# Up slabs of a hybrid trunk in four layouts: standing columns 8, 32 or 64 bytes apart, and tokens in reverse

### What is the reference?

```python
D_MODEL = 1024; SEQ = 512; DEPTH = 2; D_FF = 2816; FFN_CONV = 3

def conv_ffn(u, w_up, conv_w, conv_b, w_down):
    h = u @ w_up.astype(u.dtype)                  # (512, 1024) @ (1024, 5632)
    h = causal_depthwise_conv(h, conv_w, conv_b)
    gate, val = jnp.split(h, 2, axis=-1)
    return (jax.nn.silu(gate) * val) @ w_down.astype(u.dtype)

def reference(x, ...):
    for i in range(DEPTH):
        h = rms_norm(x, norm_mix_pre[i])
        mix = ssd_mixer(...) if i % 2 == 0 else pool_mixer(...)
        x = x + rms_norm(mix, norm_mix_post[i])
        f = conv_ffn(rms_norm(x, norm_ffn_pre[i]), ffn_w_up[i], ffn_conv_w[i], ffn_conv_b[i], ffn_w_down[i])
        x = x + rms_norm(f, norm_ffn_post[i])
    return x
```

### What was edited?

Of each layer's 22 up slabs, all but the first four are held in another order in w_hi and w_lo; the slab as loaded (raw) keeps its order. ACT writes and DVE reads and writes the split slab through the new order, and TensorE reads its standing columns in it: 2 elements apart ("block inside", layer 0, even slabs), 8 apart ("row inside", layer 1, even slabs) or 16 apart ("both inside", layer 1, odd slabs). For layer 0's odd slabs the order stays, and the 512 tokens are read from h_hi and h_lo, and written to the bank, from the last to the first. The last round of the loops of ACT and DVE is written out. The matmuls, their number and their values are the same.

```diff
+        def by_block(tile, form):
+            if form == "block inside":
+                return tile[:].rearrange("p (k n j) -> p k j n", k=DB, j=2)
+            if form == "row inside":
+                return tile[:].rearrange("p (j n k) -> p k j n", k=DB, j=2)
+            if form == "both inside":
+                return tile[:].rearrange("p (n k j) -> p k j n", k=DB, j=2)
+            return tile[:].rearrange("p (k j n) -> p k j n", k=DB, j=2)
...
+        FORMS = [("block inside", "tokens backward"), ("row inside", "both inside")]
+
+        def form_of(n, i=0):
+            if not isinstance(i, int):
+                n, i = n + 4, 0
+            for l in range(2):
+                if S_UP[l] + 4 <= n + 2 * i < S_DOWN[l]:
+                    return FORMS[l][n % 2]
+            return "plain"
...
-            act.activation(w_parts(n, i)[0][:], raw[n % 2][:], ACT.Copy).then_inc(hi_ready, 1)
+            form = form_of(n, i)
+            act.activation(by_block(w_parts(n, i)[0], form), by_block(raw[n % 2], "plain"),
+                           ACT.Copy).then_inc(hi_ready, 1)
...
-            hi, lo = w_parts(n, i)
-            dve.tensor_tensor(lo[:], raw[n % 2][:], hi[:].bitcast(F32), ALU.subtract).then_inc(lo_ready, 1)
+            form = form_of(n, i)
+            hi, lo = (by_block(t, form) for t in w_parts(n, i))
+            dve.tensor_tensor(lo, by_block(raw[n % 2], "plain"), hi.bitcast(F32), ALU.subtract).then_inc(lo_ready, 1)
...
-        def block_product(pe, dst, slot, j):
-            wh, wl, c = by_cols(w_hi[slot]), by_cols(w_lo[slot]), slice(j * P, (j + 1) * P)
+        def block_product(pe, dst, slot, j, form="plain"):
+            wh, wl = by_block(w_hi[slot], form), by_block(w_lo[slot], form)
+            ts = slice(None, None, -1) if form == "tokens backward" else slice(0, T)
             for k in range(DB):
-                mm = three_passes(pe, dst, wh[:, k, c], wl[:, k, c], h_hi[:, k, :], h_lo[:, k, :],
+                mm = three_passes(pe, dst[:, ts], wh[:, k, j, :], wl[:, k, j, :], h_hi[:, k, ts], h_lo[:, k, ts],
                                   k == 0, k == DB - 1)
...
-                    block_product(pe, bank[:, 4 + q, :], (S_UP[l] + s) % 2, j).then_inc(blk_done, 1)
+                    block_product(pe, bank[:, 4 + q, :], (S_UP[l] + s) % 2, j,
+                                  form_of(S_UP[l] + s, i)).then_inc(blk_done, 1)
...
-            with act.Fori(2, UP_SLABS // 2) as i:
+            with act.Fori(2, UP_SLABS // 2 - 1) as i:
                 up_act(act, 0, i)
+            up_act(act, 0, UP_SLABS // 2 - 1)
```

More of the change, by code:

```diff
@@ L1344, in _ @@
             up_act(act, 1, 1)
-            with act.Fori(2, UP_SLABS // 2) as i:
+            with act.Fori(2, UP_SLABS // 2 - 1) as i:
                 up_act(act, 1, i)
+            up_act(act, 1, UP_SLABS // 2 - 1)
             for s in range(1, DOWN_SLABS):
@@ L1420, in _ @@
             up_dve(dve, 0, 1)
-            with dve.Fori(2, UP_SLABS // 2) as i:
+            with dve.Fori(2, UP_SLABS // 2 - 1) as i:
                 up_dve(dve, 0, i)
+            up_dve(dve, 0, UP_SLABS // 2 - 1)
             for s in range(1, DOWN_SLABS - 1):
@@ L1459, in _ @@
             up_dve(dve, 1, 1)
-            with dve.Fori(2, UP_SLABS // 2) as i:
+            with dve.Fori(2, UP_SLABS // 2 - 1) as i:
                 up_dve(dve, 1, i)
+            up_dve(dve, 1, UP_SLABS // 2 - 1)
             for s in range(1, DOWN_SLABS):
```

### What does the profiler show before the change?

The page is one execution under the profiler, slowest core; times in us unless marked ns, Lnnn a source line. Parts: engine busy times, 40 slices in busy tenths (PEclk is TensorE's granted clock), DMA queues, the critical chain, the costliest instruction groups (busy, mean ns, idle before and its releaser), DMA issues.

```text
span 1175.3 us, 14741 instructions
## 1 busy us (share of the span) xinstructions
PE 1144.3 (97%) x5780; PEld 962.6 (82%) x5780; DVE 671.6 (57%) x766; ACT 522.4 (44%) x614; POOL 32.5 (3%) x87
## 2 busy tenths in 40 slices
PE   5999999999999999999999999999999999999997
PEld 5877888888788898888888888899888888888886
DVE  4567777878743666556556422387555565562124
ACT  5467676767522544434443311265443344341113
POOL 5000000000100000000000000000000000000000
PEclk9999999999999999999999999999999999999999
DMA  8142343433322413232233322511223323323221
GB/s 283 50 151 77 117 132 114 129 123 127 100 96 82 144 37 124 91 107 96 84 106 107 108 86 94 178 56 48 99 87 107 103 75 107 107 72 109 106 72 71
DMA packets 85227, 122.26 MB, mean 104 GB/s; under 512 B 4150, under 2 KB 71198, under 8 KB 85182
## 3 DMA queue, kind: packets, MB, share of 16 engines
q1 hardware_dynamic: 84592, 121.37, 31.3%
q10 hardware_dynamic: 590, 0.25, 0.1%
HBM read 119.44 MB, written 2.16 MB: 103 GB/s over the span
## 4 chain that ended last, share of the span: by engine, by line
PE 91%; DVE 5%; ACT 2%; DMA 1%; issue 0%; SPq 0%; DVEq 0%; ACTq 0%
PE bank L884 25%; PE bank L270 20%; PE bank L272 19%; PE bank L271 19%; PE bank L656 2%; PE bank L665 1%; DVE w_lo L267 1%; DMA raw<-in_ssd_w_in 1%; DVE stage L334 1%; DMA raw<-in_pool_w 1%; DVE xres L311 1%; PE bank L610 1%; PE bank L583 1%; DVE stage L306 1%; DVE tmp L390 1%; ACT w_hi L262 0%
## 5 line engine op out<-in xcount | busy, mean ns | idle before, releaser
L270 PE MATMUL bank<-h_hi,w_hi 128*128 128x512 f32 (+1 forms) x1024 | 392.7, 383 | 3.9 <-DVE h_lo L355 3.9
L272 PE MATMUL bank<-h_hi,w_lo 128*128 128x512 f32 (+1 forms) x1024 | 389.3, 380 | 0.0
L271 PE MATMUL bank<-h_lo,w_hi 128*128 128x512 f32 (+1 forms) x1024 | 389.1, 380 | 0.0
L267 DVE TENSOR_TENSOR w_lo<-raw,w_hi 128x2048 fp32r<-128x2048 f32 x91 | 208.5, 2291 | 223.9 <-ACT w_hi L262 223.6
L390 DVE SCALAR_TENSOR_TENSOR tmp<-bank,par,tmp 128x511 f32<-128x511 f32 (+2 forms) x248 | 185.4, 748 | 132.1 <-ACT tmp L381 119.3
L262 ACT ACTIVATE w_hi<-raw 128x2048 fp32r<-128x2048 f32 x91 | 173.4, 1906 | 169.4 <-PE bank L884 152.3
L270 PEld LDWEIGHTS bank<-h_hi,w_hi 128*128 128x128 f32 x1024 | 193.3, 189 | 41.6 <-DVE w_lo L267 3.3
L272 PEld LDWEIGHTS bank<-h_hi,w_lo 128*128 128x128 f32 x1024 | 193.3, 189 | 36.6
L271 PEld LDWEIGHTS bank<-h_lo,w_hi 128*128 128x128 f32 x1024 | 193.5, 189 | 35.1
L381 ACT ACTIVATE tmp<-bank,par 128x512 f32<-128x512 f32 x112 | 86.6, 773 | 265.0 <-PE bank L272 265.0
L884 PE MATMUL bank<-w_hi,act_hi 128*128 128x512 f32 x352 | 108.6, 390 | 0.2 <-DVE w_lo L267 0.2
(11 more groups left out here) (163 smaller groups left out, 1006.0 us busy)
## 6 DMA issues: line engine op xcount, KB each, us to landing
raw<-in_ffn_w_up SPq DMA_DIRECT2D x44, 1024.0 KB, 5.1
raw<-in_ffn_w_down SPq DMA_DIRECT2D x22, 1024.0 KB, 4.9
raw<-in_ssd_w_in SPq DMA_DIRECT2D x20, 1024.0 KB, 5.9
decay<-ac_dram SPq DMA_DIRECT2D x16, 512.0 KB, 3.9
raw<-in_ssd_w_out SPq DMA_DIRECT2D x8, 1024.0 KB, 4.9
from_start<-ac_dram SPq DMA_DIRECT2D x32, 128.0 KB, 3.8
xres<-in_x SPq DMA_DIRECT2D x4, 512.0 KB, 7.8
result<-xres SPq DMA_DIRECT2D x4, 512.0 KB, 2.6
```

Source lines behind the costliest of these rows:

```text
L267: dve.tensor_tensor(lo[:], raw[n % 2][:], hi[:].bitcast(F32), ALU.subtract).then_inc(lo_ready, 1)
L270: pe.matmul(dst, wh, xh, start=first, stop=False, **kw)
L271: pe.matmul(dst, wh, xl, start=False, stop=False, **kw)
L272: return pe.matmul(dst, wl, xh, start=False, stop=last, **kw)
```

### How fast was the old version?

| | before |
|---|---|
| median of 3 runs (lowest to highest) | 1176.93 us (1176.23 to 1177.95) |
| the profiled execution: time, span | 1177.03 us, 1175.3 us |
| TensorE busy (PE); weight loads (PEld) | 1144.3 us (97%); 962.6 us (82%) |
| DVE busy; ACT busy | 671.6 us (57%); 522.4 us (44%) |
| granted TensorE clock, mean | 0.996 |

### Did it help?

The kernel now needs 3.1% more time.

| | before | after |
|---|---|---|
| median (lowest to highest) | 1176.93 us (1176.23 to 1177.95) | 1212.45 us (1211.89 to 1214.87) |
| span of the profiled execution | 1175.3 us | 1210.7 us |
| PE busy; PEld busy | 1144.3; 962.6 us | 1168.4; 1011.4 us |
| DVE busy; ACT busy | 671.6; 522.4 us | 703.7; 560.0 us |

The medians lie 35.5 us apart: the kernel after is slower. The ratio on record is 1.0306, with a 95% interval of 1.0294 to 1.0319.

A forecast was written before the change was run, and what follows sets the result against it. The prediction took TensorE to bound the kernel where the change acts. Losses in splits, weight loads and moving stream were put at 0 + 0 + 0, giving 1177.0 us, range 1175 to 1212 us.

The forecast's parts named there:

- an element costs the same wherever it lies, for all four kinds: Likeliest case, for all four changed access orders: no extra time in splits, weight loads or token reads, 0 + 0 + 0, 1177 us.
- TensorE's full busy share: Up stage: TensorE busy for all of 190 us with 840 matmuls; the change removes and adds none, so nothing to gain.
- The small chance given to "faster": Whole kernel: chance 0.07 that the time falls by over 0.2%.
- The rival on the splits: 32 and 64 bytes: both splits double, 4.2 us more against 2.2 us of cover; about 1201 us; slower by over 0.2%: 0.41.
- The term for the weight loads: Layer 1's standing columns: put at 0; at half rate, 0.228 us against 0.226 us per matmul, 864 matmuls lose about 2 us.
- The moving stream: Layer 0's odd slabs, tokens backward: put at 0; nothing covers it; half pace would cost 98 us, held less likely.

### Why was the prediction wrong?

The forecast was no change, 1177 us, with 1175 to 1212 us as range; the time is 1212.45 us. The main cause is layer 1's strides of 32 and 64 bytes, worth 30.1 of the 35.5 us, and they act twice. With the strides in the splits alone the kernel took 1200.6 us, 24.0 us more than before, because ACT's split went from 1.90 to between 3.75 and 4.11 us and DVE's from 2.29 to between 3.81 and 4.13 us, and TensorE lost 2.7 us per pair of slabs waiting for the low parts. With the strides in TensorE's reads of its standing columns alone it took 1188.71 us, 12.1 us more: a load went from 0.19 to 0.33 us (32 bytes) and 0.30 us (64 bytes), and 24 matmuls took 5.88 and 5.68 us in place of 5.44 us, with no wait. With the other layer's two kinds alone (standing columns 8 bytes apart, tokens in reverse) it took 1183.25 us, 6.6 us more. The last round of the loops, written out by the same change, is not the cause: where a layer's slabs were left plain with that round written out, its up stage took 217.65 us, against 217.6 us before. ("More" is counted from 1176.63 us, the kernel before run beside these.)

- **The step that failed** was "an element costs the same wherever it lies, for all four kinds", chosen as the likeliest case. No row of the kernel before had a wide stride in these instructions, so nothing in it spoke for or against. The step was an assumption, and with it the terms of the sum for splits, weight loads and moving stream were all put at nothing. They measured 24.0 us, 12.1 us (layer 1's columns) and 3 us, and layer 0's 8-byte columns, in no term, another 3 us. All four kinds broke the assumption.
- **What TensorE's full busy share said** was right: it bounds the stage, and the change takes none of its work away, so there was nothing to win. The small chance given to "faster" fits that.
- **The rival on the splits** was right in mechanism and in its sum: doubled splits, 2.2 us of cover, about 2.7 us of waiting per pair, 1201 us; the strides in the splits alone gave 1200.6 us. The sum is closer than its terms. The prediction let the cover end at 513.3 us, where ACT sees the bank full, but in the kernel before TensorE had begun the next slab at 512.96 us. So a slab has 1.9 us of cover (from 511.09 us), and the other of the pair 3.2 us (its split ends at 520.68 us, the slab begins at 523.84 us). The splits grew by 3.4 us in the slab with less cover (64 bytes) and by 4.0 us in the other (32 bytes), not by 4.2 us in both. TensorE lost 1.7 and 1.0 us, where the prediction had 2.0 us and "some more". This case should have been weighed beside the others, not as the far side.
- **The term for the weight loads was mis-sized.** The prediction read a load's cost from the pace of matmuls with 256 tokens (0.114 us), took the rest of the 0.226 us as cover, and priced a doubled load at about 2 us in all. Measured: 12.1 us. Even the 8-byte columns, whose loads still last 0.19 us in the records, slow the matmuls by 0.0067 us each; at 16 bytes the loss is 0.008 us, at 64 bytes 0.010 us and at 32 bytes 0.018 us. What looked like cover did not hide the cost: at 8 bytes the load is shorter than the 0.227 us between two matmuls, and reading it in strides still delays them. Nor does the load's own length set the loss, since at 64 bytes the load is shorter than at 16 bytes (0.30 against 0.31 us) and the loss larger. How a strided load holds up the matmuls stays open.
- **The moving stream** was priced only as an all-or-nothing case (98 us at half pace). With the tokens of 432 matmuls only read backward and of another 432 only written backward, the kernel took 1179.79 us, 3.2 us more, all of it where they are read backward (5.60 instead of 5.44 us per 24 matmuls); where the bank is written backward it stayed at 5.44 us.
- **Why the parts do not add.** 24.0 + 12.1 + 6.6 = 42.7 us, but the change cost 35.5 us. Slower matmuls lengthen a pair of slabs and so give the splits more cover (read from the rows, not tried by itself): with both, TensorE's extra distance at the slab changes is (1.16 + 0.46) + (1.02 + 0.44) - 4 x 0.24 = 2.1 us per pair instead of 2.7, which over 9 pairs is 5 to 6 us of the 7 us. The rest is not explained to the last microsecond; among what else differs, an even slab's splits took 4.29 and 4.47 us when TensorE also read with strides, against 4.10 us each when it did not.
- **What was luck.** The measured 1212.45 us stands beside the upper end of the range, 1212 us, but no terms of the prediction add up to that end: its rival on the splits and its price for the loads together give 1203 us.

The Trainium skill, page "SBUF — State Buffer", section "Door 1: The DMA port swizzle (why `[64,N]` ≈ `[32,N]`)", says that SBUF has 16-byte lines and that full rate needs at least two accesses to each line. The runs agree: float32 elements 8 bytes apart, two to a line, left ACT and DVE within 0.21 us of their old time, and 16, 32 and 64 bytes made it 1.7 to 2.2 times as long. They agree for these two engines only: TensorE's matmuls did slow down with standing columns 8 bytes apart (5.60 instead of 5.44 us for 24). The same note of the page also gives 4 float32 elements as the distance one can stride for free; at exactly 4 elements, 16 bytes, ACT took 3.81 us and DVE 3.82 us, so here the measurement goes the other way.

The Trainium skill, page "TensorE: Matmul & The Clock Gate", section "LDWEIGHTS (loading the stationary operand)", gives a load's time by its number of columns alone. In these runs 128 columns took 0.19, 0.31, 0.33 or 0.30 us at 8, 16, 32 or 64 bytes, so the distance counts too.

### What carries over to other kernels?

Keep at least two float32 elements in each 16 bytes along the innermost direction of every SBUF operand, on ACT, DVE and for standing weights: one wide operand made DVE's split 1.8 times as long and ACT's 2.2 times. It matters where the split has less cover than that: with the strides in the splits alone, 3.4 us more stood against 1.9 us of cover in the slabs of 64 bytes, and 4.0 us against 3.2 us in those of 32 bytes. When TensorE bounds the stage, a layout has a second price in its pace, which shows in the distance between matmul starts and not in busy time, and which even an 8-byte step of the weights paid. If a stride cannot be avoided, measure the splits' strides and the matmuls' strides each alone and then together, since the two losses do not add (24.0 and 12.1 us alone, 30.1 us together).

### What did the runs show of the hardware that was not expected?

- 32 bytes is the dearest distance tried, not the widest: at 16, 32 and 64 bytes a weight load took 0.31, 0.33 and 0.30 us, 24 matmuls 5.64, 5.88 and 5.68 us, and ACT's split 3.81, 4.10 and 3.75 us. For loads and matmuls, 32 and 64 bytes kept their cost when they changed places between even and odd slabs; the others were not swapped. Why is open; no run here tells it.
- A backward read of the moving tokens and an 8-byte step of the standing columns cost the same, 0.16 us per 24 matmuls, though they touch different operands. Whether they share a cause was not tried. Writing a bank from its last column to its first cost nothing (5.44 us per 24).
- After a wait, the second matmul of the slab also comes late (0.33 us instead of 0.227 us with plain loads, 0.44 to 0.46 us with wide ones), so each wait costs more than the gap before its first matmul. Why is open.
